# From the last output tile to the first expert: ScalarE's order, copies on two engines, TensorE fillers, a second bank

## The chip, the cores and the metric

One core of a Trainium2 chip runs the whole program. The metric is device time in microseconds; the kernel before has a median of 1331.27 over three runs (1330.03 to 1334.78).

## What is computed

One layer of a diffusion backbone, batch 1, 1024 latent tokens and 256 context tokens of width 1024, float32. A token mixer (gated DeltaNet and Mamba-2 heads, both directions) ends in an output projection. Then comes an expert-choice mixture of experts. What matters here:

```python
x = x + mod_lat[2] * rms_norm(m_lat, norm_g[l, 1])          # m_lat: output projection
h_lat = modulate(rms_norm(x, norm_g[l, 2]), mod_lat[3], mod_lat[4])
# ec_moe(h_lat): 16 experts, each takes its best 128 of the 1024 tokens
aff = softmax(h @ router_w)                                  # 1024 x 16
gate, idx = top_k(aff.T, 128)
xs = h[idx]
hid = silu(xs @ w_gate) * (xs @ w_up)
ye = (hid @ w_down) * gate
y = zeros.at[idx].add(ye)
```

No expert can start before every token's affinity is known, since each expert picks its 128 tokens out of all 1024.

## The kernel before, in words

The work is written out by hand for each engine, as one program per engine, with counting semaphores between them. Each engine runs its own list strictly in order, so a wait in one place holds everything behind it on that engine.

**The output projection** runs over eight tiles of 128 tokens, `t` = 0 to 7 (NL = 8). TensorE multiplies a tile (L1251) into two PSUM banks, 2 and 3 for an even tile, 4 and 5 for an odd one. ScalarE squares both halves for the norm (`back_sum`, L1381) and takes a root (`back_root`, L1387). VectorE scales by it, and adds the residual (`back_x2`, L1537 and L1541); the new tile is called x2. Then TensorE's `back` (L1208) turns x2 in eight transposes into banks 6 and 7, ScalarE's `h2_t` copies both banks to SBUF as h2T (L1402, two copies of 128x512), and TensorE's `router` (L1216) and `router_sum` (L1221) give the 16 logits, with ScalarE's `logit_parts` (L1409) between them. ScalarE's `back_x2` (L1392, L1394) takes the second norm's sum of squares; VectorE's `logits` (L1557) applies that norm to the logits. `back(t)` also waits for the logits of the tile before it, since both use bank 6.

All this is woven into the matmuls of later tiles, up to the last two tiles: for `t` = 6 and 7, `back`, `router` and `router_sum` stand behind the last matmul of the projection. ScalarE's list there is: `h2_t(6)`, `back_sum(7)`, `back_root(7)`, `logit_parts(6)`, `h2_t(7)`, `back_x2(7)`, `logit_parts(7)`.

**The routing.** VectorE subtracts the maximum (L1600, L1601), ScalarE takes the exponential (L1437, ahead of which it loads a table), VectorE normalizes (L1603 to L1605). TensorE turns the affinities into bank 2 (L1266), ScalarE copies them to SBUF as `affT` (L1439). Behind the normalizing VectorE also scales tile 7 for the rows to gather (`h2_scaled`, L1552); GpSimd adds a row to it (L1691) and writes it to DRAM (L1693). SyncE waits for that write before it starts to load the experts' weights (L1145, L1150).

**The top-k.** Tokens are in two halves, so 32 rows of 512 affinities; VectorE finds eight values per round in 16 rounds of `max` (L1611), `max_index` (L1614) and `match_replace` (L1616). Short transposes and a merge of the two halves follow (L1273 to L1631). From round 14 TensorE runs fillers (`hold`, L448: a call is a matmul of 256 columns whose result nobody reads, and it shows as two instructions in the trace).

**The experts.** GpSimd gathers an expert's 128 rows (L1701). `xs_half` (L1285) turns them in two halves of four transposes each, both into bank 0, so the second half waits for ScalarE's copy of the first (`xs_copy`, L1445). `gate_up(0, 0)` (L1296) needs both halves. From there TensorE works through 16 experts; their products are 7 us pieces (gate, up, down).

The functions that the diff touches follow.

Of the kernel before, what the change touches and what calls it, by code (L numbers as in the profile page):

```python
# [5 lines left out]
P = 128  # L6
# [3 lines left out]
ACT = mybir.ActivationFunctionType  # L10
# [5 lines left out]
def hybrid_block(nc, x, c, ctx, c_ctx, ada_w, ada_b, norm_g, w_in, conv_w, conv_b, dn_A_log, dn_dt_bias,  # L16
# [47 lines left out]
    with ExitStack() as es:  # L64
# [5 lines left out]
        def sem(name):  # L70
            if name not in sems:
                sems[name] = es.enter_context(nc.semaphore(name))
            return sems[name]
# [370 lines left out]
        def hold(bank, n):  # L444

            steady = cum_mask[:].rearrange("p d n -> p (d n)")
            for _ in range(n):
                nc.tensor.matmul(bank[:, 0:2 * P], ident[:], steady, start=True, stop=True)  # L448
# [725 lines left out]
        def pe_tail(pe):  # L1174
# [25 lines left out]
            def back(t):  # L1200
                pe.wait_ge(sem("x2"), t + 1)
                if t >= 1:
                    pe.wait_ge(sem("h2T"), t)
                    pe.wait_ge(sem("lcopy"), t)
                else:
                    pe.wait_ge(sem("rcol"), 4)
                for k in range(KD):
                    last = tr(ps[6 + k // 4][:, (k % 4) * P:(k % 4 + 1) * P], x2[:, ORD[t], k * P:(k + 1) * P], ident[:])  # L1208
                last.then_inc(sem("h2ps"), 1)

            def router(t):
                s = t % 2
                pe.wait_ge(sem("h2T"), t + 1)
                for k in range(KD):
                    rows = slice(BL * (k % NB), BL * (k % NB + 1))
                    last = mm(ps[6][rows, 0:P], rwide[:, k, :], h2T[s][:, k, :], start=(k < NB), stop=(k >= KD - NB))  # L1216
                last.then_inc(sem("logit"), 1)

            def router_sum(t):
                pe.wait_ge(sem("lparts"), t + 1)  # L1220
                mm(ps[6][:, P:P + E_N], lparts[t % 2], fold2[:, 0:E_N], start=True, stop=True).then_inc(sem("lsum"), 1)  # L1221
# [37 lines left out]
                last.then_inc(sem("mps"), 1)  # L1259
            for t in range(NL - 2, NL):  # L1260
                back(t)
                router(t)
                router_sum(t)
            pe.wait_ge(sem("route"), 2)
            for q in range(NL // 2):
                last = tr(ps[2][0:E2, cols(q)], aff[:, 2 * q:2 * q + 2, :].rearrange("p s n -> p (s n)"), ident[:])  # L1266
# [12 lines left out]
            def xs_half(e, h):  # L1279
                if h == 0:  # L1280
                    pe.wait_ge(sem(f"xs_in{e % NX}"), 16 * (e // NX + 1))
                if 2 * e + h >= 1:
                    pe.wait_ge(sem("xsT"), 2 * e + h)
                for k in range(KD // 2):
                    last = tr(ps[0][:, k * P:(k + 1) * P], xs[e % NX][:, (4 * h + k) * P:(4 * h + k + 1) * P], ident[:])  # L1285
                last.then_inc(sem("xsps"), 1)

            def gate_up(e, j):
# [55 lines left out]
        def act_tail(act):  # L1344
# [39 lines left out]
            def back_root(t):  # L1384
                s = t % 2
                act.wait_ge(sem("msum"), t + 1)
                a(sm[s][:, 2:3], sm[s][:, 2:3], ACT.Sqrt, scale=1.0 / D, bias=eps1[:]).then_inc(sem("bsq"), 1)  # L1387

            def back_x2(t):
                s = t % 2  # L1390
                act.wait_ge(sem("x2"), t + 1)
                a(sqj[:, 0:D], x2[:, ORD[t], :], ACT.Square, accum_out=sm[s][:, 3:4]).then_inc(sem("bsq"), 1)  # L1392
                act.wait_ge(sem("bsq"), 5 * t + 4)
                a(sm[s][:, 3:4], sm[s][:, 3:4], ACT.Sqrt, scale=1.0 / D, bias=eps1[:]).then_inc(sem("bsq"), 1)  # L1394

            def h2_t(t):
                s = t % 2
                act.wait_ge(sem("h2ps"), t + 1)
                if t >= 2:
                    act.wait_ge(sem("logit"), t - 1)  # L1400
                for h in range(2):
                    last = a(h2T[s][:, 4 * h:4 * h + 4, :], heads(ps[6 + h][:]), ACT.Copy)  # L1402
                last.then_inc(sem("h2T"), 1)

            def logit_parts(t):
                act.wait_ge(sem("logit"), t + 1)
                if t >= 2:
                    act.wait_ge(sem("lsum"), t - 1)
                a(lparts[t % 2], ps[6][:, 0:P], ACT.Copy).then_inc(sem("lparts"), 1)  # L1409
# [6 lines left out]
                a(rowv[:, r, 512:D], ps[2 * r + 1][:], ACT.Copy).then_inc(sem("rowv"), 1)  # L1416
            mix_t(0)
            for t in range(NL + 1):
                if t >= 2:
                    h2_t(t - 2)  # L1420
                if 1 <= t <= NL:
                    back_sum(t - 1)
                    back_root(t - 1)
                if t + 1 < NL:
                    front(t + 1)
                if 1 <= t < NL:
                    back_x2(t - 1)
                if t >= 2:
                    logit_parts(t - 2)
                if t + 1 < NL:  # L1430
                    mix_t(t + 1)
                if t == NL:
                    h2_t(NL - 1)
                    back_x2(NL - 1)
            logit_parts(NL - 1)
            act.wait_ge(sem("route"), 1)
            a(aff, aff, ACT.Exp).then_inc(sem("lexp"), 1)  # L1437
            act.wait_ge(sem("affps"), 1)
            a(affT, ps[2][0:E2, :], ACT.Copy).then_inc(sem("lexp"), 1)  # L1439

            def xs_copy(e, h):
                act.wait_ge(sem("xsps"), 2 * e + h + 1)
                if e >= 2 and h == 0:
                    act.wait_ge(sem("gu"), 2 * e - 2)
                a(xsT[e % 2][:, 4 * h:4 * h + 4, :], heads(ps[0][:]), ACT.Copy).then_inc(sem("xsT"), 1)  # L1445
# [10 lines left out]
                root_of(t, yt[:, t, :])  # L1456

            xs_copy(0, 0)
            xs_copy(0, 1)
            for e in range(E_N + 1):  # L1460
                if e < E_N:
                    act.wait_ge(sem("gu"), 2 * e + 1)
# [26 lines left out]
        def dve_tail(dve, link):  # L1489
# [53 lines left out]
            def back_h2(t):  # L1543
                s = t % 2
                dve.wait_ge(sem("bsq"), 5 * t + 5)
                link(v.reciprocal(sm[s][:, 3:4], sm[s][:, 3:4]))
# [7 lines left out]
            def logits(t):  # L1554
                dve.wait_ge(sem("lsum"), t + 1)
                o = ORD[t]
                v.scalar_tensor_tensor(aff[:, o % 4 * 2 + o // 4, :], ps[6][:, P:P + E_N], sm[t % 2][:, 3:4], lbias,  # L1557
                                       ALU.mult, ALU.add).then_inc(sem("lcopy"), 1)
# [20 lines left out]
            for t in range(NL + 1):  # L1579
                if t + 1 < NL:  # L1580
                    front(t + 1)
                if 1 <= t <= NL:
                    back_sum(t - 1)
                    back_x2(t - 1)
                if t + 1 < NL:
                    front_r(t + 1)
                    mix_z(t + 1)
                if 1 <= t < NL:
                    back_h2(t - 1)
                    link(h2_scaled(t - 1))  # L1590
                    v.tensor_tensor(h2[(t - 1) % 2], h2[(t - 1) % 2], rowv[:, 2, :], ALU.add).then_inc(sem("h2"), 1)
                if t == 2:
                    scan_stored(dve)
                if t >= 2:
                    logits(t - 2)
            back_h2(NL - 1)
            logits(NL - 1)

# [6 lines left out]
            v.tensor_tensor(aff, aff, bc(lmax, E_N), ALU.mult).then_inc(sem("route"), 1)  # L1605
            h2_scaled(NL - 1).then_inc(sem("h2"), 1)

            dve.wait_ge(sem("lexp"), 2)
            for r in range(CAP // 8):
                c = slice(8 * r, 8 * r + 8)  # L1610
                link(v.max(topv[:, c], affT))  # L1611
                if r == CAP // 8 - 3:
                    v.tensor_copy(topf[:, 0:8], topi[:, 0:8]).then_inc(sem("lcopy"), 1)  # L1613
                link(v.max_index(topi[:, c], topv[:, c], affT))  # L1614
                if r < CAP // 8 - 1:
                    link(v.match_replace(affT, topv[:, c], affT, -1.0))  # L1616
            v.tensor_copy(topf, topi)
            v.tensor_copy(topfr, topi[:, ::-1])
            v.tensor_copy(topvr, topv[:, ::-1]).then_inc(sem("route"), 1)
# [18 lines left out]

            dve.wait_ge(sem("affps"), 3)
            v.tensor_scalar(same, ps[1][:, 0:P], pick[:, 1, EL:EL + 1], None, ALU.is_equal)  # L1640
            for e in range(E_N + 1):
                if e < E_N:
                    s = e % 2
                    dve.wait_ge(sem("sg"), e + 1)
                    dve.wait_ge(sem("gu"), 2 * e + 2)
                    v.tensor_tensor(hid[s], hid[s], ps[gu_bank[s] + 1][:], ALU.mult).then_inc(sem("hid"), 1)  # L1646
                if 1 <= e < E_N - 1:
                    s = (e - 1) % 2
                    dve.wait_ge(sem("down"), e)
                    if e >= 3:  # L1650
                        dve.wait_ge(sem("y_sc"), 16 * (e - 2))
                    v.tensor_scalar(ye[s][:, 0:512], ps[4][:], gateT[:, e - 1:e], None, ALU.mult)  # L1652
                    v.tensor_scalar(ye[s][:, 512:D], ps[5][:], gateT[:, e - 1:e], None, ALU.mult).then_inc(sem("ye"), 1)  # L1653
# [955 lines left out]
```

## Time and profile before

| | |
|---|---|
| median of three runs | 1331.27 us (1330.03 to 1334.78) |
| the profiled execution, its own time | 1329.57 us |
| its span | 1327.8 us |
| mean granted TensorE clock | 0.968 |
| busy: TensorE, VectorE, ScalarE, GpSimd | 91%, 57%, 32%, 17% |
| the last projection matmul ends | 888.09 us |
| the top-k's first search starts | 904.17 us |
| the first expert's first matmul starts | 949.58 us |

The span is the time between the first and the last instruction that the profiler saw; the execution's own time is 1.8 us more. Times in the text are us from the span's start. PE is TensorE, DVE is VectorE, ACT is ScalarE, POOL is GpSimd, SP is SyncE. In rows of instructions, "xN" is how many were merged; a matmul's end is modelled. A granted clock of 1.00 is the 2.4 GHz level, 0.50 the 1.2 GHz level.

### The profile page before, as it was taken

What the parts mean: (1) busy time and instruction counts of PE and PEld (TensorE: products, weight loads), DVE (VectorE), ACT (ScalarE), POOL (GpSimd) and SP (SyncE); (2) the same over time, 40 slices, a digit from 0 to 9 for tenths busy, and PEclk for the clock granted to TensorE, in tenths of its full rate; (3) what the DMA queues carried; (4) which work ended last, traced back from release to release, by engine and by line L of the source; (5) the groups of instructions that cost most, each with busy time, mean ns of one, the idle gap of its engine ahead of it and who ended that gap; (6) DMA issues with size and microseconds to landing.
All of it is one profiled execution on the core that took longest, in us unless ns stands there. A gap on an engine that the chain in (4) does not pass through costs nothing.

```text
span 1327.8 us, 15596 instructions
## 1 busy us (share of the span) xinstructions
PE 1204.3 (91%) x5996; PEld 680.7 (51%) x5996; DVE 751.0 (57%) x1073; ACT 420.2 (32%) x1065; POOL 226.4 (17%) x203
## 2 busy tenths in 40 slices
PE   4999999999998999989898999981799999999992
PEld 3555545555544554568787744440444444444440
DVE  5298999887934778569888756648300101010116
ACT  5334233213111111677676554421110101010113
POOL 0300000010000011168676100001100101010112
PEclk9999999999998999999999999995899999999996
DMA  9922365442133443377876845526699999999967
GB/s 366 293 80 80 117 192 155 138 153 95 48 116 90 86 99 93 87 197 248 267 217 220 294 174 191 190 79 237 216 340 348 323 347 322 350 318 354 318 219 197
DMA packets 200407, 274.02 MB, mean 206 GB/s; under 512 B 65365, under 2 KB 114510, under 8 KB 200334
## 3 DMA queue, kind: packets, MB, share of 16 engines
q1 hardware_dynamic: 180422, 215.82, 49.6%
q0 software_dynamic: 13840, 50.86, 12.5%
q10 hardware_dynamic: 6072, 6.35, 1.4%
q8 instruction: 48, 0.79, 0.2%
q14 instruction: 25, 0.20, 0.0%
HBM read 221.03 MB, written 51.97 MB: 206 GB/s over the span
## 4 chain that ended last, share of the span: by engine, by line
PE 68%; DVE 15%; DMA 7%; issue 3%; ACT 3%; SPq 3%; POOLq 0%; DVEq 0%; ACTq 0%
PE ps L2131 21%; PE ps L1296 17%; PE ps L1319 8%; PE ps L1251 7%; PE ps L475 3%; DVE arena L2500 2%; DMA arena<-ada_w 2%; DVE arena L2571 2%; DVE arena L2569 2%; DMA arena<-w_in 2%; PE ps L2030 1%; DMA scan_dram<-arena 1%; PE ps L1285 1%; DVE arena L1614 1%; DMA tok_dram<-arena 1%
## 5 line engine op out<-in xcount | busy, mean ns | idle before, releaser
L2131 PE MATMUL ps<-arena 128*128 128x512 f32 (+1 forms) x1072 | 425.5, 555 | 5.1 <-DMA arena<-w_in 5.1
L2131 PEld LDWEIGHTS ps<-arena 128*128 128x128 f32 x1072 | 201.8, 191 | 206.1 <-issue 195.8
L1296 PE MATMUL ps<-arena 128*128 128x512 f32 x512 | 225.2, 593 | 1.4 <-ACT arena L1445 1.4
L2500 DVE SCALAR_TENSOR_TENSOR arena<-arena,taps 128x1024 f32<-128x1024 f32 x160 | 207.4, 1296 | 5.5
L1296 PEld LDWEIGHTS ps<-arena 128*128 128x128 f32 x512 | 95.9, 190 | 115.7 <-issue 113.8
L1646 DVE TENSOR_TENSOR arena<-arena,ps 128x512 f32<-128x512 f32 x16 | 11.0, 688 | 221.7 <-PE ps L1296 221.7
L1251 PE MATMUL ps<-arena 128*128 128x512 f32 x256 | 115.5, 597 | 1.0 <-DMA arena<-w_out 0.6
L1319 PE MATMUL ps<-arena 128*128 128x512 f32 x256 | 112.5, 592 | 0.0
L1319 PEld LDWEIGHTS ps<-arena 128*128 128x128 f32 x256 | 47.5, 190 | 54.0 <-issue 54.0
L1251 PEld LDWEIGHTS ps<-arena 128*128 128x128 f32 x256 | 46.5, 190 | 51.5 <-issue 49.5
L1463 ACT ACTIVATE arena<-ps 128x512 f32<-128x512 f32 x16 | 9.6, 598 | 197.1 <-PE ps L1296 197.1
L1728 POOL DMA_INDIRECT y_dram<-arena x14 | 22.3, 1594 | 287.9 <-DVE arena L1653 287.9
L2315 ACT ACTIVATE arena<-arena,vcols 128x1280 f32<-128x1280 f32 (+1 forms) x20 | 25.9, 1298 | 141.7 <-DVE arena L2500 141.5
L475 PE MATMUL ps<-arena 128*128 128x128 f32 x448 | 64.4, 289 | 6.9 <-DVE arena L750 5.2
L1445 ACT ACTIVATE arena<-ps 128x512 f32<-128x512 f32 x32 | 19.0, 594 | 143.3 <-PE ps L1285 143.3
L475 PEld LDWEIGHTS ps<-arena 128*128 128x128 f32 x448 | 57.5, 199 | 10.9 <-issue 5.7
L1652 DVE TENSOR_SCALAR arena<-ps,arena 128x512 f32<-128x512 f32 x14 | 10.5, 751 | 91.7 <-PE ps L1319 91.7
L725 DVE TENSOR_TENSOR arena<-arena,neg_mask 128x512 f32<-128x512 f32 (+1 forms) x36 | 51.2, 1455 | 16.2 <-DMA arena<-g_dram 16.2
L2516 DVE SCALAR_TENSOR_TENSOR arena<-arena,silu_c 128x256 f32<-128x256 f32 x112 | 57.0, 508 | 4.0
L1936 POOL DMA_DIRECT2D arena<-ada_w x16 | 14.5, 904 | 260.9 <-DVE arena L2516 218.4
L448 PE MATMUL ps<-cum_mask,ident 128*128 128x256 f32 x74 | 20.0, 416 | 31.2 <-DVE arena L1613 31.2
L869 POOL TENSOR_TENSOR arena<-arena,gates 128x1280 f32<-128x1280 f32 x4 | 9.3, 2343 | 213.4 <-DVE arena L2500 193.2
(345 smaller groups left out, 1550.9 us busy)
## 6 DMA issues: line engine op xcount, KB each, us to landing
arena<-exp_w_gate SPq DMA_DIRECT2D x16, 2048.0 KB, 10.9
arena<-exp_w_up SPq DMA_DIRECT2D x16, 2048.0 KB, 9.2
arena<-exp_w_down SPq DMA_DIRECT2D x16, 2048.0 KB, 10.8
arena<-ada_w POOLq DMA_DIRECT2D x16, 1024.0 KB, 6.6
arena<-w_in SPq DMA_DIRECT2D x28, 512.0 KB, 4.0
arena<-ada_w SPq DMA_DIRECT2D x4, 2048.0 KB, 19.7
arena<-x SPq DMA_DIRECT2D x16, 512.0 KB, 7.2
arena<-g_dram SPq DMA_DIRECT2D x16, 512.0 KB, 4.9
```

Of the source, the lines that this page charges most:

```text
L475: last = mm(out[:, h * P:(h + 1) * P], lhsT[:, h, :], rhs[:, h, :], start=True, stop=True)
L725: return nc.vector.tensor_tensor(out, out, bh(neg_mask[:, d, :], n), ALU.add)
L1251: last = mm(ps[2 + 2 * s + h][:], mixT[s][:, k, :], wo[:, k, h * 512:(h + 1) * 512], start=(k == 0), stop=(k == KD - 1))
L1296: last = mm(ps[gu_bank[s] + j][:], xsT[s][:, k, :], ew[s][j][:, k, :], start=(k == 0), stop=(k == KD - 1))
L1319: last = mm(ps[down_bank(e) + h][:], hidT[s][:, k, :], ew[s][2][:, k, h * 512:(h + 1) * 512], start=(k == 0), stop=(k == KF - 1))
L1728: p.indirect_dma_start(y_dram, bass.IndirectOffsetOnAxis(ap=idxT[:, e:e + 1], axis=0), ye[e % 2], None, compute_op=ALU.add).then_inc(sem(" ...
L2131: last = mm(ps[3 * (m % 2) + gi][:, 0:w], wring[(m + 1) % NW][:, k, :], hT[:, k, o:o + w], start=(k == 0), stop=(k == KD - 1))
L2315: ins = a(dst, cacc[n_conv(mm) % 2][:, 0:w], ACT.Silu, bias=bcol)
L2500: ins = v.scalar_tensor_tensor(accg, cin_l[ci % 2][:, j // 3:j // 3 + GR, j % 3:j % 3 + GW], tp[:, j:j + 1], accg, ALU.mult, ALU.add)
L2516: ins = v.scalar_tensor_tensor(out, blk[:, k, :], silu_c[:, k, 0:1], out, ALU.mult, ALU.add)
L2569: link(v.tensor_tensor(tm, yo4[:, :, j, j + 1:BL].unsqueeze(3).to_broadcast([P, 3, n, j]), z4[:, :, j, 0:j].unsqueeze(2).to_broadcast([P, ...
L2571: link(v.tensor_tensor(z4[:, :, j + 1:BL, 0:j], z4[:, :, j + 1:BL, 0:j], tm, ALU.subtract))
```

## The change

On ScalarE, `back_sum(7)` and `back_root(7)` go ahead of `h2_t(6)`. `h2_t(7)` is split: ScalarE copies bank 6 only, behind `back_x2(7)` (`h2_first`), and VectorE copies bank 7; so `router(7)` waits for one count more. TensorE gets `hold` calls on bank 2: four behind `back(6)`, two behind `router_sum(6)`, two behind `back(7)`, five behind `router_sum(7)`. ScalarE's copy of the affinities goes; the first round of the top-k reads bank 2, and its `match_replace` writes `affT`. The first expert's second half goes to bank 4, is turned without a wait, and is copied by VectorE.

```diff
             def router(t):
-                pe.wait_ge(sem("h2T"), t + 1)
+                pe.wait_ge(sem("h2T"), t + 1 if t < NL - 1 else NL + 1)
...
             for t in range(NL - 2, NL):
                 back(t)
+                hold(ps[2], (4, 2)[t - NL + 2])
                 router(t)
                 router_sum(t)
+                hold(ps[2], (2, 5)[t - NL + 2])
...
             def xs_half(e, h):
-                if 2 * e + h >= 1:
+                if e >= 1:
                     pe.wait_ge(sem("xsT"), 2 * e + h)
-                    last = tr(ps[0][:, ...], xs[e % NX][...], ident[:])
+                    last = tr(ps[4 if e == 0 and h == 1 else 0][:, ...], xs[e % NX][...], ident[:])
...
+            def h2_first(t):
+                act.wait_ge(sem("h2ps"), t + 1)
+                act.wait_ge(sem("logit"), t - 1)
+                a(h2T[t % 2][:, 0:4, :], heads(ps[6][:]), ACT.Copy).then_inc(sem("h2T"), 1)
...
             for t in range(NL + 1):
-                if t >= 2:
+                if 2 <= t < NL:
                     h2_t(t - 2)
                 if 1 <= t <= NL:
                     back_sum(t - 1)
                     back_root(t - 1)
+                if t == NL:
+                    h2_t(t - 2)
...
                 if t == NL:
-                    h2_t(NL - 1)
                     back_x2(NL - 1)
+                    h2_first(NL - 1)
             logit_parts(NL - 1)
             act.wait_ge(sem("route"), 1)
             a(aff, aff, ACT.Exp).then_inc(sem("lexp"), 1)
-            act.wait_ge(sem("affps"), 1)
-            a(affT, ps[2][0:E2, :], ACT.Copy).then_inc(sem("lexp"), 1)
...
             xs_copy(0, 0)
-            xs_copy(0, 1)
...
+            dve.wait_ge(sem("h2ps"), NL)
+            dve.wait_ge(sem("logit"), NL - 2)
+            v.tensor_copy(h2T[(NL - 1) % 2][:, 4:8, :], heads(ps[7][:])).then_inc(sem("h2T"), 1)
             back_h2(NL - 1)
             logits(NL - 1)
...
-            dve.wait_ge(sem("lexp"), 2)
+            dve.wait_ge(sem("affps"), 1)
             for r in range(CAP // 8):
                 c = slice(8 * r, 8 * r + 8)
-                link(v.max(topv[:, c], affT))
+                left = ps[2][0:E2, :] if r == 0 else affT
+                link(v.max(topv[:, c], left))
...
-                link(v.max_index(topi[:, c], topv[:, c], affT))
+                link(v.max_index(topi[:, c], topv[:, c], left))
                 if r < CAP // 8 - 1:
-                    link(v.match_replace(affT, topv[:, c], affT, -1.0))
+                    link(v.match_replace(affT, topv[:, c], left, -1.0))
...
             v.tensor_scalar(same, ps[1][:, 0:P], pick[:, 1, EL:EL + 1], None, ALU.is_equal)
+            dve.wait_ge(sem("xsps"), 2)
+            v.tensor_copy(xsT[0][:, 4:8, :], heads(ps[4][:])).then_inc(sem("xsT"), 1)
```

## Rows read from the trace of the kernel before

**Rows 1.** The chain that ended last, 888 to 950 us: start, us, what
```profile
893.44 1.23 DVE arena L1541
...
894.96 1.96 PE ps L1208 x8
896.93 1.09 ACT arena L1402 x2
...
903.55 0.60 ACT arena L1439
...
942.50 4.36 DMA arena<-h_dram,arena
...
946.90 0.67 PE ps L1285 x4
...
949.58 7.13 PE ps L1296 x16
```

**Rows 2.** Timeline of TensorE's matmuls, same stretch: start, us, instruction
```profile
887.50 0.59 PE L1251 MATMUL ps<-arena 128*128 128x512 f32 x1
887.93 1.04 PE L1208 MATMUL ps<-ident,arena 128*128 128x128 f32 x8
890.14 0.65 PE L1216 MATMUL ps<-arena 128*32 128x128 f32 x16 [1.17 <-ACT arena L1402]
891.98 0.40 PE L1221 MATMUL ps<-arena 128*128 128x16 f32 x2 [1.20 <-ACT arena L1409]
...
898.07 1.08 PE L1216 MATMUL ps<-arena 128*32 128x128 f32 x16 [1.18 <-ACT arena L1402]
899.60 0.61 PE L1221 MATMUL ps<-arena 128*128 128x16 f32 x2 [0.45 <-ACT arena L1409]
902.48 1.03 PE L1266 MATMUL ps<-ident,arena 128*32 128x128 f32 x4 [2.27 <-DVE arena L1605]
934.72 5.41 PE L448 MATMUL ps<-cum_mask,ident 128*128 128x256 f32 x16 [31.20 <-DVE arena L1613]
...
942.43 4.05 PE L448 MATMUL ps<-cum_mask,ident 128*128 128x256 f32 x18
```

**Rows 3.** Timeline of ScalarE around tile 7 and the softmax
```profile
889.97 0.60 ACT L1381 ACTIVATE arena<-ps 128x512 f32<-128x512 f32 x1
...
897.91 1.06 ACT L1392 ACTIVATE arena<-arena 128x1024 f32<-128x1024 f32 x1
...
899.29 0.26 ACT L1409 ACTIVATE arena<-ps 128x128 f32<-128x128 f32 x1
899.57 1.28 ACT L1437 ACT_TABLE_LOAD   x1
901.23 0.31 ACT L1437 ACTIVATE arena<-arena 128x128 f32<-128x128 f32 x1 [0.38 <-DVE arena L1601]
```

**Rows 4.** Timeline of VectorE: logits of tiles 6 and 7, then h2_scaled
```profile
894.58 0.23 DVE L1557 SCALAR_TENSOR_TENSOR arena<-ps,arena 128x16 f32<-128x16 f32 x1
...
900.32 0.23 DVE L1557 SCALAR_TENSOR_TENSOR arena<-ps,arena 128x16 f32<-128x16 f32 x1 [0.74 <-PE ps L1221]
...
902.34 1.28 DVE L1552 SCALAR_TENSOR_TENSOR arena<-arena 128x1024 f32<-128x1024 f32 x1
```

**Rows 5.** Windows: PE, PEld, DVE, ACT, POOL busy, PEclk, DMA share, GB/s
```profile
893.50:894.00 0.50, 0.00 (x0) 0.00 (x0) 0.50 (x1) 0.00 (x0) 0.00 (x0) 0.80 0.00 0
938.00:938.50 0.50, 0.50 (x4) 0.44 (x3) 0.47 (x2) 0.00 (x0) 0.00 (x0) 0.82 0.76 303
```

**Rows 6.** VectorE's groups by shape: busy, mean ns | idle before, releaser
```profile
L1572 DVE COPY arena<-ps 128x512 f32<-128x512 f32 x2 | 1.4, 686 | 0.1
L780 DVE TENSOR_TENSOR arena<-ps,eG 128x512 f32<-128x512 f32 x16 | 11.0, 688 | 16.0 <-PE ps L569 16.0
L1508 DVE TENSOR_TENSOR arena<-arena 128x512 f32<-128x512 f32 x8 | 5.5, 692 | 0.3
```

**Rows 7.** The 16 gathers of experts' rows (L1701): issue to landing
```profile
DMA to landing us min/median/max: 4.4/9.2/9.9
```

More of the change, by code:

```diff
@@ L1281, in xs_half @@
                     pe.wait_ge(sem(f"xs_in{e % NX}"), 16 * (e // NX + 1))
-                if 2 * e + h >= 1:
+                if e >= 1:
                     pe.wait_ge(sem("xsT"), 2 * e + h)
                 for k in range(KD // 2):
-                    last = tr(ps[0][:, k * P:(k + 1) * P], xs[e % NX][:, (4 * h + k) * P:(4 * h + k + 1) * P], ident[:])
+                    last = tr(ps[4 if e == 0 and h == 1 else 0][:, k * P:(k + 1) * P], xs[e % NX][:, (4 * h + k) * P:(4 * h + k + 1) * P], ident[:])
                 last.then_inc(sem("xsps"), 1)
```

## The prediction

> **What bounds the kernel now.** I read the chain that ended last first [rows 1]. In the projection and again from 949.58 on it is TensorE alone, so nothing there can shrink by this change. Between the last projection matmul and the first expert's, from 888.09 to 949.58, it hops between engines: each instruction stands alone on its engine and its whole duration counts. The change works only in these 61.5 us. The timelines of the single engines [rows 2 to 4] show what each hop waits for, and the windows [rows 5] the granted clock: it was 1.00 until 893.8 (a mean of 0.80 in 893.5 to 894.0 is 0.3 us at 1.00 and 0.2 us at 0.50), after TensorE had worked only 1.05 us since 889; it came back at 938.2, 3.5 us after the old fillers began at 934.72.
>
> I keep the clock times of the trace of before and ask how much earlier each event comes.
>
> **Step 1, back_sum(7) first.** The last matmul ends at 888.09 (887.50 plus 0.59 [rows 2]), but ScalarE squares that tile only from 889.97 [rows 3], behind both copies of `h2_t(6)`, which need transposes that end at 888.97. After, the squares start at 888.13: 1.84 earlier. Squares, root, scaling and residual follow with nothing else on their engines, so x2 of tile 7, which ended at 894.67 [rows 1], ends at 892.83.
>
> What is now queued behind: `h2_t(6)`, `router(6)`, `router_sum(6)`, `logits(6)`, for which `back(7)` waits as well. From the squares to `router_sum(6)` it took 2.01 (889.97 to 891.98 [rows 2, 3]). After, the two copies (1.09 [rows 1]), the router (0.65 [rows 2]) and two hand-offs of 0.05 come into that stretch: 888.13 + 2.01 + 1.84 = 891.98, as before. It ends at 892.4, 0.4 ahead of x2, so the later copies cost nothing; `logits(6)` and `back(7)` still follow x2. Worth **1.84**.
>
> **Step 2, the fillers.** A filler instruction took 0.225 at the full clock (4.05 for 18 [rows 2]), a call of two 0.45. Four calls take 1.8 from 888.97, and `router(6)` isn't ready before 890.97: hidden. Two calls from 892.4 end at 893.3, where `back(7)` could start at 893.12 (894.96 minus 1.84). Two calls behind `back(7)` end at 895.06, where `router(7)` is ready at 894.94. That is between 0 and 0.3 late for both; instructions in one stream overlap by some 0.16 (887.93 lies ahead of 888.09 [rows 2]), so I take 0. Five calls (2.25) fill the wait for the softmax.
>
> What the fillers may bring is the clock. No row shows it with fillers here. From below: it falls as before, and they cost instead (first rival). From above: it stays. I take the upper end: after, no idle stretch of TensorE is over 0.4 us until the affinities are turned. At the full clock the eight transposes of `back(7)` take 1.04 in place of 1.94 (tile 6's row against tile 7's), 16 router matmuls 0.65 in place of 1.08, `router_sum` 0.40 in place of 0.61 [rows 1, 2]. Worth 0.90 + 0.43 + 0.21 = **1.54**.
>
> **Step 3, h2T on two engines.** From the transposes' end (896.92) to `router(7)` (898.07) took 1.15 [rows 1, 2]. After, VectorE's copy takes 0.686 [rows 6] plus hand-offs of 0.08: 0.77. ScalarE isn't later: from its square of x2 to the next instruction it took 1.38 (897.91 to 899.29 [rows 3]), so it is free at 894.23, with transposes ending at 894.16, and half of 1.09 follows. Worth **0.38**. `logit_parts(7)` also had to wait for that square's root: 0.45 from the router's end to `router_sum(7)` [rows 2], 0.35 after: **0.10**. VectorE's new wait holds `back_h2(7)` and `logits(7)` only, needed later.
>
> So the logits (900.32 [rows 4]) come 3.86 earlier. The table load then ends some 0.2 ahead of the exponential, where it was 0.38 (900.85 against 901.23 [rows 3]): still hidden.
>
> **Step 4, no copy of the affinities.** The top-k started when the copy ended, at 904.15 [rows 1]. After, the transposes end by 903.51 or sooner, and what is late next is VectorE's own `h2_scaled`, 902.34 to 903.62 [rows 4], ahead of the top-k in its queue. Worth **0.50**. The first round's three searches read PSUM. A sum of 512 columns took 688 ns with a PSUM operand and 692 ns without [rows 6]; I take 0 for all three.
>
> The Trainium skill ("VectorE: DVE Perf Modes", the section on the TRN2 errata) gives VectorE 120 fixed cycles from PSUM against 58 from SBUF. As an estimate from it the three would cost 0.19 us more, and the sum would be 5.0 in place of 5.2; the rows just named don't show that difference.
>
> **Step 5, the first rows in two banks.** From the first transpose (946.90) to the first expert matmul (949.58) took 2.68 [rows 1]. After: eight transposes (1.04 to 1.1), VectorE's copy (0.69), hand-offs 0.08: 1.83. Worth **0.85**. ScalarE's copy runs beside the second four transposes. VectorE has nothing due in between.
>
> **Queues not edited.** SyncE starts the weights after GpSimd has written tile 7; that follows `h2_scaled` and moves 3.86 too. The gather (4.36 [rows 1]) follows the top-k.
>
> **Bound on the later clock.** The old fillers run 5.41 in the top-k's last rounds, 934.72 to 940.13, just ahead of the merge's transposes 0.3 later. Had the clock not come back within them, 16 at 0.45 would take 7.2: up to 1.5 lost. If it comes back as it did, 0, which I take.
>
> **Sum.** 1.84 + 1.54 + 0.38 + 0.10 + 0.50 + 0.85 = 5.2 us. Against the profiled execution, 1329.57, that gives 1324.4. The median of the three runs is 1.70 above that execution, so 1331.27 minus 5.2: **1326.1**, 0.39% less.
>
> **First rival, the fillers don't hold the clock.** It falls at about 893.8 again. Then `back(7)` ends near 895.06, two calls at half clock (1.8) hold `router(7)` until 896.8, it takes 1.08, and five calls at 4.5 block the turning of the affinities until about 902.5; those take 1.03 [rows 2]. The top-k starts at 903.6: 0.6 gained there, 0.85 in step 5, about 1.4 in all: 1329.8. For it speaks that the clock fell here before; against, that TensorE then had 1.05 us of work in 4.8 us, and after has about five times that.
>
> **Second rival, step 1 is cut short.** A matmul's end is modelled. If the last tile's signal reaches ScalarE only with the transposes behind it (888.97), step 1 gives 0.96 instead of 1.84: 1327.0. No row shows ScalarE waiting for that signal alone.
>
> **Third rival, slower: the gather meets the weights.** The first gather landed in 4.4 while others in the experts' loop took a median of 9.2, up to 9.9 [rows 7]. DMA is still 0.76 busy in 938.0 to 938.5 [rows 5] with the weights' stream, and the gather moves from 942.50 to 938.1. Were the stream to stay where it is, the gather could cost 5.5 more, and TensorE, whose fillers end at 946.48, would idle 5.9 and run some 3.5 at the half clock, 1.7 more: 7.2 minus 5.2, 2.0 slower, 1333.3. It decides once the stream's end moves by less than some 0.5 us; it is released by `h2_scaled`, which moves 3.86, so that is unlikely.
>
> **How the numbers follow.** Forecast 0.72, first rival 0.12, second 0.12, third 0.04. The range takes in the first rival, the later clock (1.5) and a median that stands to the profiled execution without the 1.70: 1323.8 to 1330.4. About 0.5%, 6.7 us, is what a measurement here can tell from no change. The sum lies inside it; only if the runs come 1.5 lower than it is the kernel faster by more: 0.12. Slower by more needs the third rival and worse: 0.03. Within: 0.85.
>
> **What would show it.** ScalarE's squares of tile 7 at about 888.1; granted clock 1.00 until the affinities are turned, then 0.50 in the top-k; `router(7)` near 894.9 taking 0.65; the first `max` straight behind `h2_scaled`, near 899.8; the gather near 938.1 landing in 4.4; the first expert near 944.4. A clock of 0.50 before 898, a filler that TensorE's next real work waits for, a PSUM `max` much over 0.68, or a gather that lands late would prove me wrong.

## The result and the profile after

The changed kernel has a median of 1324.47 us over seven runs (1320.70 to 1326.94), the kernel before on the same chip 1330.17 (1327.97 to 1334.78). The ratio is 0.9946, with a 95% interval from 0.9931 to 0.9961: faster, by about the 0.5% that I had called the edge of what can be seen. The quotient of the two medians is 0.9957, 0.43% less, so the size is known to some 0.15% only. The profiled execution took 1324.75, 4.82 less than the one of before; its span is 1323.0.

"The stage" below is the time from the end of the last projection matmul to the start of the first expert matmul. Before it was 61.49 (888.09 to 949.58 [rows 1, 2]); after it is 56.58 (888.18 to 944.76). From the first expert to the end of the span it is 378.2 in both.

TensorE's timeline after, from the last projection matmuls to the first expert; L448 are the fillers:

```profile
884.50 3.68 PE L1251 MATMUL ps<-arena 128*128 128x512 f32 x8
888.02 1.04 PE L1208 MATMUL ps<-ident,arena 128*128 128x128 f32 x8
888.89 1.89 PE L448 MATMUL ps<-cum_mask,ident 128*128 128x256 f32 x8
891.03 0.64 PE L1216 MATMUL ps<-arena 128*32 128x128 f32 x16 [0.25 <-ACT arena L1404]
892.07 0.40 PE L1221 MATMUL ps<-arena 128*128 128x16 f32 x2 [0.40 <-ACT arena L1416]
892.32 1.11 PE L448 MATMUL ps<-cum_mask,ident 128*128 128x256 f32 x4
893.26 1.04 PE L1208 MATMUL ps<-ident,arena 128*128 128x128 f32 x8
894.14 1.03 PE L448 MATMUL ps<-cum_mask,ident 128*128 128x256 f32 x4
895.10 0.64 PE L1216 MATMUL ps<-arena 128*32 128x128 f32 x16
896.14 0.39 PE L1221 MATMUL ps<-arena 128*128 128x16 f32 x2 [0.40 <-ACT arena L1416]
896.38 2.40 PE L448 MATMUL ps<-cum_mask,ident 128*128 128x256 f32 x10
898.80 0.61 PE L1268 MATMUL ps<-ident,arena 128*32 128x128 f32 x4
930.41 6.24 PE L448 MATMUL ps<-cum_mask,ident 128*128 128x256 f32 x16 [31.00 <-DVE arena L1623]
936.58 0.43 PE L1275 MATMUL ps<-ident,arena 32*128 32x32 f32 x4
938.39 0.32 PE L1278 MATMUL ps<-ident,arena 128*128 128x128 f32 x1 [1.38 <-DVE arena L1641]
938.55 4.05 PE L448 MATMUL ps<-cum_mask,ident 128*128 128x256 f32 x18
942.88 1.09 PE L1287 MATMUL ps<-ident,arena 128*128 128x128 f32 x8 [0.28 <-DMA arena<-h_dram,arena]
```

These answer to [rows 2] (the transposes of the first expert are one row here, since the second four no longer wait). Tile 7's transposes take 1.04 where they took 1.94, its router 0.64 where it took 1.08, and no real work waits long behind a filler, but for one place: the old fillers of the top-k now take 6.24 where they took 5.41, and the merge's transposes (L1275) start right behind them, with no wait of their own.

The first gather, from the chain that ended last, lands in 4.22 (4.36 before [rows 1]):

```profile
938.61 4.22 DMA arena<-h_dram,arena
```

ScalarE's squares of tile 7, then VectorE's copy of bank 7, its scaling and the first round of searches, which read PSUM, and the first search of the second round, which doesn't:

```profile
888.22 0.60 ACT L1383 ACTIVATE arena<-ps 128x512 f32<-128x512 f32 x1 [7.39 <-PE ps L1251]
```
```profile
894.34 0.69 DVE L1604 COPY arena<-ps 128x512 f32<-128x512 f32 x1 [1.28 <-PE ps L1208]
...
898.66 1.28 DVE L1558 SCALAR_TENSOR_TENSOR arena<-arena 128x1024 f32<-128x1024 f32 x1
899.86 0.68 DVE L1621 MAX8 arena<-ps 32x8 f32<-32x512 f32 x1
...
900.65 0.68 DVE L1624 FIND_INDEX8 arena<-arena,ps 32x8 uint32<-32x512 f32 x1
...
901.44 0.67 DVE L1626 MATCH_REPLACE8 arena<-arena,ps 32x512 f32<-32x512 f32 x1
902.14 0.68 DVE L1621 MAX8 arena<-arena 32x8 f32<-32x512 f32 x1
...
944.01 0.69 DVE L1652 COPY arena<-ps 128x512 f32<-128x512 f32 x1 [4.83 <-PE ps L1287]
```

The squares wait for the matmul and start 0.04 behind its end. A search in PSUM takes what one in SBUF takes, and a whole round 2.28 in both (899.86 to 902.14 here, 904.17 to 906.45 before). The windows after (busy PE, PEld, DVE, ACT, POOL, then the granted clock, DMA share, GB/s) answer to [rows 5]:

```profile
894.00:901.00 7.00, 5.00 (x39) 3.43 (x37) 4.57 (x12) 2.77 (x7) 0.97 (x1) 1.00 0.00 1
901.00:903.00 2.00, 0.00 (x0) 0.00 (x0) 1.90 (x6) 0.00 (x0) 1.70 (x2) 0.60 0.00 0
...
935.00:936.00 1.00, 1.00 (x5) 0.86 (x4) 0.97 (x4) 0.00 (x0) 0.00 (x0) 0.73 0.17 66
```

The clock holds 1.00 over the whole routing and falls at 901.4, once the top-k has begun. It comes back at 935.5, 5.1 us after the old fillers began; before, it took 3.5.

### The profile page after: what moved, and what is told of

Same layout as the page of the kernel before. It is cut to its first block, busy times and chain, and to the rows that moved or that the text cites. A ratio compares the mean times of both kernels' runs of the same rounds, so it can differ in the third digit from the quotient of the medians.

```text
span 1323.0 us, 15648 instructions
## 1 busy us (share of the span) xinstructions
PE 1206.3 (91%) x6022; PEld 683.3 (52%) x6022; DVE 753.2 (57%) x1075; ACT 418.8 (32%) x1062; POOL 229.1 (17%) x203
## 3 DMA queue, kind: packets, MB, share of 16 engines
q10 hardware_dynamic: 6072, 6.35, 1.4%
## 4 chain that ended last, share of the span: by engine, by line
PE 71%; DVE 14%; DMA 5%; issue 4%; ACT 3%; SPq 2%; POOLq 0%; DVEq 0%; ACTq 0%
PE ps L2143 23%; PE ps L1298 17%; PE ps L1321 8%; PE ps L1251 7%; PE ps L475 2%; DVE arena L2583 2%; DVE arena L2512 2%; DVE arena L2581 2%; DMA arena<-w_in 1%; DMA arena<-ada_w 1%; PE ps L2042 1%; DMA scan_dram<-arena 1%; DVE arena L725 1%; PE ps L1287 1%; PE ps L569 1%
## 5 line engine op out<-in xcount | busy, mean ns | idle before, releaser
L448 PE MATMUL ps<-cum_mask,ident 128*128 128x256 f32 x100 | 27.3, 418 | 31.0 <-DVE arena L1623 31.0
```

## The experiments

Each run left a profile. "Search" is when the first search starts, counted from the end of the last projection matmul; "to end" is from there to the end of the span; "fillers" is the duration of the old fillers in the top-k. A clock dip is a stretch at 0.50 in the first expert's matmuls.

```
run                   search  stage  to end  fillers  clock dips at first expert
before                 16.07  61.49  439.71   5.41
e1_before_again        16.08  62.02  441.98   6.47    yes
e2_before_look3        16.06  61.45  439.65   5.81
e2_before_look4        16.06  61.40  439.59   5.91
e4_before_look5        16.07  62.02  441.91   6.35    yes
e4_before_look6        16.07  61.34  439.59   5.62
after                  11.68  56.58  434.82   6.24
e1_after_again         11.68  56.38  434.60   5.39
e3_after_again2        11.67  57.13  435.37   6.76
e4_after_again3        11.68  56.95  435.21   6.57
e1_no_fillers          13.18  57.67  436.08   5.86
e1_fillers_only        14.56  59.86  438.08   5.68
e2_old_order           13.49  58.67  436.85   6.43
e2_affT_copy           11.89  56.61  436.04   6.01
e3_h2_one_engine       12.05  56.60  434.84   5.12
e3_two_banks_only      16.07  61.40  439.59   6.68
e3_early_scale_hold    12.74  58.40  436.65   6.30
e4_early_scale_wait    11.19  55.76  435.25   5.39
```

The search repeats within 0.02 over the executions of one kernel (16.06 to 16.08, 11.67 to 11.68), so one execution of a variant can be read by it. The stage doesn't: the old fillers took between 5.12 and 6.76.

**The kernels again, unchanged.** First five more profiles of the kernel before, then three of the changed one.

> The kernel before, timed against itself, with a second profile. Sum theory: the stage from the end of the last projection matmul to the first expert matmul lasts 61.5 us again within 0.5, and the ratio is 1.000 within 0.002; runs differ elsewhere, not in this stage. Rival (the profiled execution of before was a lucky one in this stage): the stage is 1 to 3 us longer than 61.5, because the clock falls sooner or comes back later in other executions.

Ratio 0.9993 (0.9975 to 1.0012). The rival had a point: this execution had a clock dip that the first profile hadn't. Windows of this run around its first expert matmul, which starts at 946.34:

```profile
943.00:946.00 3.00, 1.67 (x10) 0.84 (x8) 0.00 (x0) 0.90 (x2) 0.94 (x1) 1.00 0.93 313
946.00:947.00 1.00, 0.66 (x2) 0.33 (x3) 0.00 (x0) 0.98 (x2) 0.00 (x0) 0.89 0.90 332
947.00:950.00 3.00, 3.00 (x5) 1.32 (x4) 0.00 (x0) 0.59 (x1) 0.00 (x0) 0.50 0.26 105
950.00:951.00 1.00, 1.00 (x3) 0.38 (x2) 0.00 (x0) 0.00 (x0) 0.00 (x0) 0.91 0.00 0
```

TensorE had idled around both transposes, then ran its first expert matmuls at 0.50 for 3.4 us. That costs 1.7 (8.83 for the first sixteen, 7.13 elsewhere), and the stage was 0.5 longer, since the old fillers took 6.47.

> The kernel before once more, for its clock. Theory (an uncertain dip): in some executions the clock falls to 0.50 just ahead of the first expert, where TensorE idles three times around the transposes, and some 1.7 us are lost behind the stage; the first profile of before had none, the second had one. From the stage's start to the end then 441.5 to 442 us with a dip, 439.5 to 440.3 without. Rival (the spread of the runs lies ahead of this stage alone): 439.5 to 440.3 in every look.

> The same kernel and the same theories as for the look ahead of it: 441.5 to 442 us from the stage's start to the end if the clock dips ahead of the first expert, 439.5 to 440.3 if not. Two looks without a dip make it rarer than one in four.

> The kernel before: 439.5 to 439.9 us from the last projection matmul to the end without a clock dip ahead of the first expert, 441.5 to 442 with one (one of four looks so far).

> As the look ahead of it: 439.5 to 439.9 us without a clock dip, 441.5 to 442 with one.

Only e4_before_look5 dipped: two of six executions, at 441.95 to end against 439.64. Of these 2.3 us the dip itself, behind the stage, is 1.7; the rest is the old fillers, which took longest in just these two (6.35 and 6.47). The clock had also fallen earliest there, 4.2 and 4.4 us behind the last projection matmul, against 5.7 to 6.7 in the other four. The mean of the six to end is 440.4.

> The changed kernel again. Sum theory (the change is worth what the stage shows, 4.9 to 5.2 us): stage 56.6 within 0.5, ratio 0.9955 to 0.9970. Rival (the gain is really 7 us or more, of which one profiled execution of each shows only a part): ratio 0.993 to 0.995 once more, and the stage under 56.

> The changed kernel a third time, for the size of the gain in timed runs. Stage theory: 4.9 us from the stage plus up to 0.6 on average from dips ahead of the first expert that the kernel before has in some executions; ratio 0.9950 to 0.9968, stage 56.4 to 56.6, no dip. Rival (a further gain that the stage doesn't hold): ratio below 0.9945, or more than 5.2 us between the looks' distances from stage start to end.

> The changed kernel, for the size in timed runs. Stage theory: its mean lies 4.9 to 6 us below that of the kernel before on the same chip, ratio 0.9955 to 0.9965; stage to end 434.6 to 435.4. Rival (a further gain elsewhere): 6.5 us or more below, ratio under 0.9950 again.

Ratios 0.9952 (0.9935 to 0.9968), 0.9949 (0.9930 to 0.9967) and 0.9964 (0.9945 to 0.9983). Medians were 6.70, 6.51 and 5.32 below before on the same chip, 5.70 the first time: 6.1 on average, 0.46%; the four ratios average 0.47%. The first two of these ratios lie just below the ranges that I had given, and e3_after_again2 missed its stage (57.13 for at most 56.6), since the old fillers took 6.76. No dip in four executions; the mean to end is 435.0, 5.4 below before: 4.9 in the stage (56.76 against 61.62), 0.5 behind it. What the repeats add is where most of the spread of the runs lies: the end of the projection lay between 881.89 and 895.33 over these executions, in code that the change doesn't touch. In windows of 10 us from 400 to 880 the granted clock was below 1.00 in nine of 48 in the execution that ended the projection at 894.35, and in four in the one at 884.32. Against that spread the stage is constant within 0.8 for each kernel.

**The fillers.**

> The changed kernel without its four new groups of fillers. If the fillers keep the clock: it falls to 0.50 near 894 as in the kernel before, the eight transposes of tile 7 or the router after them take about twice as long, and the stage grows by 1.0 to 1.6 us to some 58. Rival (the shorter waits of TensorE alone keep the clock): 1.00 until 898, stage 56.6.

```diff
-                hold(ps[2], (4, 2)[t - NL + 2])
                 router(t)
                 router_sum(t)
-                hold(ps[2], (2, 5)[t - NL + 2])
```

TensorE's timeline of this run behind the last tile:

```profile
891.67 0.64 PE L1216 MATMUL ps<-arena 128*32 128x128 f32 x16 [1.97 <-ACT arena L1402]
892.71 0.61 PE L1221 MATMUL ps<-arena 128*128 128x16 f32 x2 [0.40 <-ACT arena L1414]
893.84 1.94 PE L1208 MATMUL ps<-ident,arena 128*128 128x128 f32 x8 [0.52 <-DVE arena L1561]
896.56 1.08 PE L1216 MATMUL ps<-arena 128*32 128x128 f32 x16 [0.78 <-DVE arena L1602]
```
```profile
892.00:893.00 1.00, 0.60 (x14) 0.34 (x6) 0.97 (x2) 0.28 (x1) 0.00 (x0) 0.77 0.00 0
```

The clock fell at 892.5 (0.77 in 892 to 893), 3.7 us behind the last projection matmul, sooner than in any of the six executions of before: the shorter waits alone didn't keep it. The three rows behind the first run at the lower level, and the search comes 1.50 later. Over all runs the picture is the same: tile 7's transposes took 1.04 to 1.06 in the ten executions with the fillers, 1.94 in the eight without. The ratio to before is 0.9959 (0.9940 to 0.9978).

> The kernel before with the four groups of fillers alone. If the clock is worth 1.54 us by itself: granted clock 1.00 until 901, stage 59.9 to 60.3. Rival (with the old order the fillers stand in front of real work, the first four calls ahead of the router of tile 6): no gain or a loss, stage 61.2 to 62.

The edit puts the two `hold` lines, with their four groups, into the kernel before. The search comes 1.51 sooner than in the kernel before, with the clock at 1.00 until it starts; the stage is 59.86. That the total is the forecast 1.54 is luck in part:

```profile
900.25 0.40 PE L1221 MATMUL ps<-arena 128*128 128x16 f32 x2 [0.88 <-ACT arena L1411]
902.91 0.61 PE L1268 MATMUL ps<-ident,arena 128*32 128x128 f32 x4
```

With the old order and both copies on ScalarE the router's 0.43 is lost again in a wait for ScalarE (0.88 ahead of `router_sum(7)`, 0.45 before [rows 2]). In its place the affinities are turned in 0.61 instead of 1.03, which counts here because ScalarE's copy of them still follows. The ratio in timed runs, 1.0001 (0.9983 to 1.0018), doesn't show it, though the medians differ by 1.6 (1330.18 against 1331.78): a warning of how little such runs resolve.

**The other parts, each undone or done alone.**

> The changed kernel with ScalarE's old order alone: the copies of tile 6 stand ahead of the squares of tile 7 again. Sum theory: the squares start near the copies' end, 1.8 us later against the last matmul, and the stage is 56.5 + 1.8 = 58.3 us. Rival (x2 of tile 7 is not what the chain waits for once the other parts are in): under 57.2.

```diff
-                if 2 <= t < NL:
+                if t >= 2:
                     h2_t(t - 2)
...
-                if t == NL:
-                    h2_t(t - 2)
```

Search 13.49, 1.81 later: the sum theory. The stage, 58.67, is 0.4 over it, with old fillers of 6.43.

> The changed kernel with ScalarE's copy of the affinities back and the top-k's first round on SBUF. Price of the prediction: 0.5 us more. Price by the new trace: the transposes now end 0.4 us sooner at the full clock, so that the copy would end only some 0.2 us behind VectorE's scaling of tile 7; stage 56.7. The first three searches keep 0.68 us each either way.

```diff
+            act.wait_ge(sem("affps"), 1)
+            a(affT, ps[2][0:E2, :], ACT.Copy).then_inc(sem("lexp"), 1)
...
-            dve.wait_ge(sem("affps"), 1)
+            dve.wait_ge(sem("lexp"), 2)
...
-                left = ps[2][0:E2, :] if r == 0 else affT
+                left = affT
```

Search 11.89, 0.21 later, not 0.5. With the clock at 1.00 the affinities are turned sooner, and a copy would end just behind VectorE's scaling: more than half of what I had credited to the dropped copy, the fillers alone would have given. (The 1.2 us more behind the first expert are in the last writes of the output.)

> The changed kernel with both copies of tile 7's h2T on ScalarE behind back_x2. By the new trace the second copy ends 0.4 to 0.5 us behind VectorE's: first search at 12.1 us, stage 56.8 to 57.4. Rival (the copies are hidden behind fillers or the softmax): 11.7 us, stage 56.5.

```diff
-                a(h2T[t % 2][:, 0:4, :], heads(ps[6][:]), ACT.Copy).then_inc(sem("h2T"), 1)
+                for h in range(2):
+                    a(h2T[t % 2][:, 4 * h:4 * h + 4, :], heads(ps[6 + h][:]), ACT.Copy).then_inc(sem("h2T"), 1)
...
-            v.tensor_copy(h2T[(NL - 1) % 2][:, 4:8, :], heads(ps[7][:])).then_inc(sem("h2T"), 1)
```

Search 12.05, 0.37 later: the copies are on the path. The stage, 56.60, doesn't show it, because in this execution the old fillers took only 5.12.

> The kernel before with the second bank for the first expert's rows alone. Sum theory: 1.88 us from the first transpose to the first expert matmul in place of 2.68, stage 60.6 to 61.1 depending on when the old fillers get the clock back. Rival (VectorE's copy is late): 2.3 us or more.

The edit is the last part of the change (bank 4, no wait, VectorE's copy) in the kernel before. From the first transpose to the first expert 1.88, as in the changed kernel. The stage, 61.40, is above the 60.6 to 61.1 that I had given, because the old fillers took 6.68 and held the merge up by 0.9.

**A version beyond the change.**

> The changed kernel with two more steps: VectorE scales tile 7 ahead of its logits, where it waits 1.5 us for them, so that the top-k starts when the affinities are turned; and the old fillers of the top-k start a round sooner and are ten, so that the clock is back before they end. First search at 11.25 to 11.3 us behind the last projection matmul in place of 11.68; merge never held up; stage 55.7 to 56.1, 0.4 to 0.8 less than the changed kernel. Rival (the earlier load of the weights or the scaling gets in the way): stage 56.5 or more. In timed runs the difference to the changed kernel is too small to be seen.

```diff
-            hold(ps[3], 8)
+            hold(ps[3], 10)
...
             back_h2(NL - 1)
+            h2_scaled(NL - 1).then_inc(sem("h2"), 1)
             logits(NL - 1)
...
-            h2_scaled(NL - 1).then_inc(sem("h2"), 1)
...
-                if r == CAP // 8 - 3:
+                if r == CAP // 8 - 4:
```

The rival won, in a way I hadn't thought of. VectorE's subtraction in this run, and GpSimd's add at the same time:

```profile
897.60 0.29 DVE L1610 TENSOR_REDUCE arena<-arena 128x8 f32<-128x128 f32 x1
897.92 1.84 DVE L1611 TENSOR_TENSOR arena<-arena 128x128 f32<-128x128 f32 x1
```
```profile
897.27 2.34 POOL L1703 TENSOR_TENSOR arena<-arena 128x1024 f32<-128x1024 f32 x1 [11.31 <-DVE arena L1558]
```

The subtraction, 0.29 elsewhere, lasts until 0.15 behind the end of GpSimd's add, which the early scaling let loose. The longer fillers failed too: they ended 1.7 ahead of the merge, and the clock dipped during the fillers behind it (0.50 from 940.3 to 943.7), which took 5.74 instead of 4.05. The ratio to before is 0.9960 (0.9937 to 0.9982).

> The changed kernel with VectorE's scaling of tile 7 ahead of its logits, and GpSimd's add to that tile held until the affinities are normalized. If GpSimd's add, running beside it, was what stretched VectorE's subtraction from 0.29 to 1.84 us: the subtraction takes 0.29 again, the first search starts 11.25 to 11.3 us behind the last projection matmul in place of 11.68, stage 56.0 to 56.5. Rival (the early scaling itself holds the softmax up): first search at 12 us or later.

```diff
                     pool.wait_ge(sem("h2"), NL)
+                    pool.wait_ge(sem("route"), 2)
                     p.tensor_tensor(h2[t % 2], h2[t % 2], rowv[:, 2, :], ALU.add).then_inc(sem("h2"), 1)
```

This is the changed kernel with the early scaling, the old fillers as they were, and this wait. The subtraction and the add in this run:

```profile
894.92 0.29 DVE L1611 TENSOR_TENSOR arena<-arena 128x128 f32<-128x128 f32 x1
```
```profile
896.59 2.33 POOL L1704 TENSOR_TENSOR arena<-arena 128x1024 f32<-128x1024 f32 x1 [13.62 <-DVE arena L1615]
```

The subtraction takes 0.29 again, the search starts at 11.19, the stage is 55.76, the shortest of all (1.3 of it went again in the last writes of the output, which landed later in this execution: 379.5 from the first expert to the end). Its ratio to before is 0.9938 (0.9916 to 0.9960), its median 1322.94, where the changed kernel's in the same session was 1326.49. The search is 0.49 sooner than in the changed kernel; another 0.4 of the shorter stage is only that the old fillers took 5.39 here. The timed intervals overlap, so that the whole is faster than the changed kernel is not shown.

## Why the prediction was right and wrong

**The steps were right.** I had the search 4.36 sooner; it was 4.39. Undone one at a time, ScalarE's order is worth 1.81 (I said 1.84), the fillers 1.50 (1.54), the second engine for h2T 0.37 (0.38). The first rows in two banks gave 0.80 (0.85). Two terms were mis-sized: the wait ahead of `router_sum(7)` shrank from 0.45 to 0.40, where I had taken 0.10, and step 4's 0.50 is 0.21 for the copy once the clock is up; 0.29 of it the faster turning of the affinities would have given without that step. It was right that VectorE's scaling is late next, and that PSUM costs the searches nothing (2.28 a round in both). The Trainium skill's fixed cycles ("VectorE: DVE Perf Modes", the section on the TRN2 errata) would, by the estimate, have made the three 0.19 longer; the trace doesn't show it. The first rival fell (1.00 until 901), the second too (squares 0.04 behind the matmul), and the gather landed in 4.2, against the third.

**The bound on the clock's return was real.** I took 0 of a possible 1.5. In four executions of the changed kernel the time from the first search to the merge's first transposes was 36.3 to 37.2, in six of before 36.3 to 36.9: against the shortest, a mean loss of 0.55 in the changed kernel and 0.23 in the one before, 0.4 in the profiled execution after. It varies from one execution to the next in both kernels (old fillers of 5.4 to 6.8 after, 5.4 to 6.5 before); whether the change adds to it is not shown.

**Wrong was the step to the chances.** I wrote that about 0.5%, 6.7 us, is what a measurement here can tell from no change, and gave 0.85 to a time within it. No row stood behind that edge. The 95% intervals of the four comparisons reach 0.15 to 0.19% (2.0 to 2.5 us) to either side, and all four end below 1: the forecast 5.2 us was itself twice what these runs tell from no change. By the first measurement the gain is 0.54% (0.39 to 0.69), by the mean of four 0.47%, so whether it is over 0.5% is not shown, and that the first one came out above is partly luck.

The sum also put a term at nothing. It came from one execution of before, and that execution was a good one: its fillers were the shortest of six, and it had no dip at the first expert. The dip is 1.7 us in two of six executions of before and in none of four after, some 0.5 on average. Over all profiled executions the difference is 5.4, over the four timed comparisons 6.1. With a sum of 5.2 and an edge at 6.7, and runs of one kernel spread over 6 us or more, 0.12 for "faster by more" was too little. The stated range did hold the time (1324.47 in 1323.8 to 1330.4), 1.6 below the forecast 1326.1; 1.1 of that is the kernel before, whose median over seven runs is 1330.17 where three had given 1331.27.

**Open.** Whether the second bank ends the dip at the first expert: it never dipped there in eleven executions with two banks, and in two of seven with one (the one with the fillers alone among them). Both dips stand with old fillers of 6.35 or more; four executions with two banks had 6.43 to 6.76, one of them the kernel before with the second bank alone, and no dip. That speaks for the second bank, but it is too few to say so. And whether the 0.7 between the profiled executions and the timed runs is anything: it is less than what the part ahead of the stage varies by.

## What to carry to other kernels

In a stretch where engines take turns, a sum over single rows predicted most moves here to a few hundredths. Undo one part at a time and read the stretch, not the whole time, since the whole hides 1.5 us; and see which rows moved, since the fillers alone gave the forecast total by other rows. Take what a measurement can tell from the intervals of runs of the same kernel, not from a round figure. Before forecasting from one profile, look at several executions of the same kernel: what its clock did in that one is a draw. And before moving work into an engine's idle time, see what that work releases on other engines.

## What was not expected of the hardware

GpSimd's add held a VectorE subtraction of two SBUF operands for 1.84 us instead of 0.29, until the add had ended, while a reduction of one operand beside it took its usual 0.29. With the add held back it took 0.29 again (e4_early_scale_wait). Such a hold is what the Trainium skill describes ("SBUF — State Buffer", the section on two separate sides): VectorE and GpSimd share a pair of ports as an exclusive lock, held for a whole instruction, and a VectorE instruction with two SBUF inputs needs it against a GpSimd one that reads SBUF. The searches of the top-k, which ran beside the same add in both kernels (from 900.02 in the changed one, from 903.71 in the one before, where they read SBUF), kept their 0.68.

When the clock falls and returns differs from one execution of a kernel to the next more than I had thought: in six of the kernel before it fell between 4.2 and 6.7 us behind the last projection matmul, and in the one of the changed kernel without fillers 3.7 us behind it, after a wait of 1.97 and a part of one of 0.40.
